# One decoder layer on eight cores: the tokens turned for each core, and the relative-position bias rows built from a short near part and a filled far part

## The chip, the cores and the metric

The kernel runs on the 8 cores of one Trainium2 chip, one launch, all data in fp32. Each core computes 64 of the 512 output tokens and nothing passes between cores. The metric is the device time in microseconds of the slowest core.

## What is computed

The reference is one hybrid decoder layer over 512 tokens of width 1024: an attention sub-layer with two head groups that share one input projection, then a SwiGLU network of hidden width 2816, each with modulation computed from a conditioning vector `c`.

```python
mod = silu(c) @ w_ada + b_ada                 # shift, scale, gate, twice
h = rmsnorm(x, g_mix) * (1 + sc_m) + sh_m
proj = h @ w_in                               # qa ka va qb kc vc ksl vsl kwn vwn gates
o_a = moba_attention(qa, ka, va, tab_a)       # 8 heads; with 512 tokens: all causal keys
o_b = nsa_attention(qb, k_cmp, v_cmp, ksl, vsl, kwn, vwn, gates, tab_b)
x = x + gt_m * (concat(o_a, o_b) @ w_out)
h2 = rmsnorm(x, g_ffn) * (1 + sc_f) + sh_f
x = x + gt_f * ((silu(h2 @ w_g) * (h2 @ w_u)) @ w_down)
```

The logits of the first group, and of the selected and the window branch of the second, get a bias `tab[head, bucket(query - key)]` with 32 buckets; from a distance of 128 on all keys are in the last bucket. Keys behind the query are masked. The compressed branch works on 31 overlapping blocks of 32 tokens (stride 16), for keys and for values, which pass a small two-layer network; a block counts for a query that stands at or behind its last token.

## The kernel before, in words

Every core projects keys and values of all 512 tokens and queries of its own 64. The engines' programs are written out by hand, with semaphores between them; no scheduler moves anything. SyncE issues almost all loads, in one fixed order.

**Start.** The transposed x comes in four loads `xs` of 8 x 576 columns in all: 512 tokens and the core's own 64 once more (`XW = SEQ + TOK`). ScalarE squares them (L457), VectorE adds up (L650, L653), TensorE sums over partitions (L965) and spreads the reciprocal roots (L973), and ScalarE copies them to `rsb` (L472, L473). On the side TensorE multiplies the bias table `rel` with a one-hot matrix `oneh` of 33 x 576, which differs from core to core (L958, L959). The result `bvs`, 16 heads x 576 distances, is written by ScalarE's DMA queue to a DRAM table `bias_by_distance` (L476), followed on the same queue by the loads `wgl` and `w2` (L477, L478), and then by ScalarE's first `hhi`.

**Phases 1 to 3.** The projections are done in three phases of 8 steps, one step for each 128 rows of the model width. The 24 weight tiles `wraw` (two slots lie in `KTb`) are split by ScalarE into `whi` (L468, `w_high`) and by VectorE into `wlo` (L683, `w_low`); h is split into `hhi` (L482) and `hlo` (L676), and the own tokens go to `ho` (L483). TensorE makes three passes over the halves (L987, L1008). Phase 1 gives the compressed branch's keys and values (banks 0 and 1, turned so that tokens are columns) and keys `ka`; phase 2 gives the second group's; phase 3 gives `va`. VectorE also adds up the later modulation (`late`, L698 and L701, tiles `ring_a`, `VA`, `biasb`), and SyncE issues each further tile of it only when VectorE has used an earlier one (L317). In phase 2 TensorE computes the queries (L998) and turns the keys (L1048), which ScalarE copies to `KTa` and `KTb` (`kT_out`, L520). In phase 3 it computes the compressed branch's hidden layer from `R` (`hidden`, L1130), which needs `qbd` (L789) too.

**GpSimd's queue.** After phase 1 it issues four moves SBUF to SBUF, `Kst<-kcE` (L419), which put even and odd tokens on the two halves of the partitions, then the two loads of `biasa` (L412, `bias_in(0)`), adds the position embedding into `R` (L429), and issues the two loads of `biasb` once 8 late tiles are used. Each of these loads has 64 partitions, one for each query, of 4 rows of 512 floats. Row i starts one float further on in `bias_by_distance`, so the rows overlap. From the end of phase 3 on it issues the first nine 1 MB loads of the network's weights (L440).

**Attention and the rest.** Twelve tiles of logits (4 of the first group with `biasa`, 8 with `biasb`) are biased and reduced by VectorE (L845), which reads the bias row backwards, exponentiated by ScalarE (L575), turned by TensorE (L1068) and multiplied with the values. Output projection (L1183), network (L1253, L1272) and output follow, while SyncE loads 1 MB tiles of weights into slots that come free.

```python
def w_high(w):
    act.wait_ge(*raw_sem(w))
    if w >= 2: act.wait_ge(s_pw, split_free(w))
    nc.scalar.activation(split(0, w), raw_slot(w), ACT.Copy).then_inc(s_whi, 1)
```

Of the kernel before, what the change touches and what calls it, by code (L numbers as in the profile page):

```python
# [39 lines left out]
NCMP = (SEQ - CL) // CS + 1  # L40
NC = 32
XW = SEQ + TOK
BVW = SEQ + TOK
# [15 lines left out]
N_COLS = C_VALID + 1  # L59
# [12 lines left out]
def layer(nc, xT, xo, cols, shc, oneh, rel, off, gain, ada_e, ada_l, wkv1, wkv2, wq, w1, wo, gu0, gu1, dn,  # L72
          wgl, w2, out):
    bvd = nc.dram_tensor("bias_by_distance", (16, BVW), F32, kind="Internal").ap()

    with ExitStack() as top:
# [21 lines left out]
        xst = sb("xst", [P, 2, 5])  # L98
# [8 lines left out]
        rsb = sb("rsb", [P, XW])  # L107
# [9 lines left out]
        with ExitStack() as c:  # L117
            buf4 = sb("buf4", [P, 4, XW], F32, c)
# [10 lines left out]
        top.enter_context(nc.sbuf_tensor("rest_of_buf4", [P, 4 * XW - 4 * HALF], F32))  # L129
# [29 lines left out]
        with ExitStack() as c:  # L159
            xs = sb("xs", [P, KD, XW], F32, c)  # L160
        with ExitStack() as c:
            kcE = sb("kcE", [P, 2, 2, 256], F32, c)
            Kst = sb("Kst", [P, 2, 2, 256], F32, c)
            R = sb("R", [P, 2, CL // 2, 2, NC], F32, c)
            hidn = sb("hidn", [P, 256], F32, c)
            hv = sb("hv", [P, 2, 2, 4, NC], F32, c)
            hk = sb("hk", [P, 2, 2 * NC], F32, c)
# [7 lines left out]
        onehS = KTa[0:33, 0:2, :].rearrange("p j n -> p (j n)")  # L175
        bvs = KTa[0:16, 2:4, :].rearrange("p j n -> p (j n)")
# [26 lines left out]
        s_bias = [sem(f"bias{i}_in") for i in range(2)]  # L203

        s_fp = [(sem(f"ffn{i}_in"), 16) for i in range(6)] + [(s_bias[0], 48), (s_bias[1], 48), (s_kstin, 80)]
# [12 lines left out]
        s_R, s_Rz, s_gelu, s_hT, s_hTe, s_kc, s_kce, s_kcs, s_kcst, s_kcn = map(  # L218
            sem, "R_built R_zero gelu_done hidT_psum hidT_evac kc_psum kc_evac kc_ss kc_std kc_normed".split())
# [183 lines left out]
        def _(pool):  # L403
# [17 lines left out]
            nc.gpsimd.memset(R[:, :, :, :, NCMP:NC], 0.0).then_inc(s_Rz, 1)  # L421
            pool.wait_ge(s_bvd, 16)
            bias_in(0)
            pool.wait_ge(s_kstin, 64)
            for kv in range(2):
                for g in range(2):
                    win = view(Kst[:, kv, g, :], [[1, CL // 2], [CS // 2, NCMP]])
                    pe_ = view(par[:, C_PE + 16 * kv:C_PE + 16 * kv + 16], [[1, CL // 2], [0, NCMP]])
                    nc.gpsimd.tensor_tensor(R[:, kv, :, g, 0:NCMP], win, pe_, ALU.add).then_inc(s_R, 1)  # L429

            pool.wait_ge(s_lc, 8)
            bias_in(1)
# [10 lines left out]
        def _(act):  # L443
# [15 lines left out]
            nc.scalar.activation(xst[:, 0, 0:4], ps[2][:, 0:4], ACT.Sqrt, bias=eps[:, :], scale=1.0 / D)  # L459
            nc.scalar.activation(xst[0:TOK, 0, 4:5], ps[2][0:TOK, 4:5], ACT.Sqrt, bias=eps[0:TOK, :], scale=1.0 / D  # L460
# [74 lines left out]
            w_high(KD + 7)  # L535
            act.wait_ge(s_qss, 1)
# [21 lines left out]
            w_high(2 * KD + 3)  # L558
            w_high(2 * KD + 4)
# [4 lines left out]
            act.wait_ge(s_used, I_C + 4)  # L564
            nc.scalar.activation(hidn[:, :], MISC[:, 0:256], ACT.Gelu_apprx_tanh).then_inc(s_gelu, 1)
# [71 lines left out]
        def _(dve):  # L637
# [22 lines left out]
            def prepare(kk):  # L660
# [15 lines left out]
                STT(hlo[:, kk, :], tb(kk)[:, 0:SEQ], sh[:, c_], hhi[:, kk, :].bitcast(F32), ALU.add, ALU.subtract  # L676
# [704 lines left out]
```

## Time and profile before

| | us |
|---|---|
| median of 2 runs | 285.67 (285.62 to 285.71) |
| the profiled execution | 279.26 |
| its span, slowest core (core 0) | 277.5 |
| spans of the eight cores | 273.4 to 277.5 |
| TensorE busy | 229.5 (83%) |
| VectorE busy | 123.5 (45%) |
| ScalarE busy | 79.7 (29%) |
| DMA moved | 86.27 MB, mean 311 GB/s |

The profiled execution is 1.8 us longer than the span of its slowest core; that is what lies around the first and the last instruction. Busy times count instructions at work, not those that wait. PE is TensorE, DVE VectorE, ACT ScalarE, POOL GpSimd; a name with a q is the engine's own sequencer, which issues transfers. DMA queue 0 is GpSimd's, 1 is SyncE's and 10 is ScalarE's. The granted clock is given as a share of full speed.

### The profile page before, as it was taken

To read this page: it belongs to the slowest core of one execution; us is meant where nothing else is said; L and a number is where in the kernel's file an instruction comes from. 1 tells how busy PE (TensorE), PEld (TensorE's weight loads), DVE (VectorE), ACT (ScalarE), POOL (GpSimd) and SP (SyncE) were. 2 spreads that over 40 slices of the span, in tenths; PEclk is the share of its full clock that TensorE was granted. 3 is DMA by queue.
4 is the path that set the end of the run, shared out by engine and by line. 5 is a ranking of instruction groups with operands and counts; after the bars stand their busy time and mean duration, and the time that the engine had idled before them with its cause. 6 is when DMAs were issued, how large, how long until landed. Compare 5 with 4: busy or idle time off the path is not lost.

```text
span 277.5 us, 3135 instructions; the slowest of 8 cores (273.4 to 277.5 us)
## 1 busy us (share of the span) xinstructions
PE 229.5 (83%) x1192; PEld 130.1 (47%) x1192; DVE 123.5 (45%) x228; ACT 79.7 (29%) x156; POOL 18.5 (7%) x31
## 2 busy tenths in 40 slices
PE   0357999999998699689999996896699999967652
PEld 0045677767754378456687663442233334312110
DVE  0535477778470845757474879832900000100002
ACT  1733123232730142334325745551300101000000
POOL 5000000000508000000002202000000000000000
PEclk9998699999999999779999999999589999999998
DMA  5999999999999999998999999999999999999961
GB/s 157 304 331 340 315 332 328 333 311 325 335 275 255 334 279 361 313 321 273 284 317 302 348 339 346 339 342 347 345 338 306 328 346 343 344 338 338 352 235 39
DMA packets 18799, 86.27 MB, mean 311 GB/s; under 512 B 2347, under 2 KB 2987, under 8 KB 12896
## 3 DMA queue, kind: packets, MB, share of 16 engines
q1 hardware_dynamic: 16024, 73.15, 80.6%
q0 software_dynamic: 2064, 12.06, 13.5%
q10 hardware_dynamic: 696, 0.87, 1.0%
q8 instruction: 9, 0.15, 0.2%
q14 instruction: 6, 0.05, 0.0%
HBM read 85.25 MB, written 0.30 MB: 308 GB/s over the span
## 4 chain that ended last, share of the span: by engine, by line
DMA 44%; PE 36%; DVE 9%; SPq 4%; issue 3%; ACT 3%; DVEq 0%
PE ps L1253 13%; DMA main<-dn_dram 12%; DMA wraw<-wkv_dram 10%; DMA ring_a<-ada_l_dram 9%; PE ps L987 8%; DMA VA<-ada_l_dram 7%; DMA KTb<-wkv_dram 6%; PE ps L1130 3%; PE ps L1183 3%; DVE acc_l L701 2%; PE ps L1059 1%; PE ps L1086 1%; PE ps L1272 1%; PE ps L1068 1%; SPq L328 1%
## 5 line engine op out<-in xcount | busy, mean ns | idle before, releaser
L987 PE MATMUL ps<-whi,hhi 128*128 128x512 f32 x96 | 40.6, 423 | 1.9 <-ACT VB L553 1.9
L987 PE MATMUL ps<-whi,hlo 128*128 128x512 f32 x96 | 38.6, 403 | 0.0
L987 PE MATMUL ps<-wlo,hhi 128*128 128x512 f32 x96 | 38.5, 401 | 0.0
L701 DVE SCALAR_TENSOR_TENSOR acc_l<-ring_a,silc,acc_l 128x1024 f32<-128x1024 f32 x24 | 30.7, 1281 | 7.0 <-DMA ring_a<-ada_l_dram 6.5
L683 DVE TENSOR_TENSOR wlo<-wraw,whi 128x512 fp32r<-128x512 f32 (+1 forms) x20 | 15.9, 795 | 20.9 <-ACT whi L468 20.9
L468 ACT ACTIVATE whi<-wraw 128x512 fp32r<-128x512 f32 (+1 forms) x20 | 14.3, 715 | 35.5 <-PE ps L987 20.1
L987 PEld LDWEIGHTS ps<-whi,hhi 128*128 128x128 f32 x96 | 18.4, 192 | 12.7 <-issue 6.5
L987 PEld LDWEIGHTS ps<-whi,hlo 128*128 128x128 f32 x96 | 18.6, 194 | 4.3
L987 PEld LDWEIGHTS ps<-wlo,hhi 128*128 128x128 f32 x96 | 18.5, 193 | 3.4
L925 DVE TENSOR_TENSOR actn<-ps,sil 128x512 f32<-128x512 f32 (+1 forms) x3 | 1.9, 647 | 38.6 <-ACT sil L630 38.6
L1253 PE MATMUL ps<-ringz,xof 128*64 128x512 f32 (+1 forms) x64 | 15.6, 643 | 0.7 <-ACT xof L623 0.7
L932 DVE TENSOR_TENSOR h<-ps,mod 128x256 f32<-128x256 f32 x2 | 0.8, 421 | 29.4 <-PE ps L1272 29.4
L1272 PE MATMUL ps<-main,actT 128*64 128x512 f32 x32 | 7.7, 605 | 5.6 <-DMA main<-dn_dram 5.6
L582 ACT ACTIVATE PT<-ps 128x512 f32<-128x512 f32 x12 | 7.1, 597 | 15.0 <-PE ps L1068 15.0
L1068 PE MATMUL ps<-shp,L 128*128 128x128 f32 x48 | 7.4, 281 | 4.4 <-DVE L L861 3.4
L1068 PEld LDWEIGHTS ps<-shp,L 128*128 128x128 f32 x48 | 5.3, 141 | 11.6 <-DVE L L861 7.3
L998 PE MATMUL ps<-main,ho 128*64 128x512 f32 x32 | 7.7, 604 | 3.6 <-DMA main<-wq_dram 3.5
L630 ACT ACTIVATE sil<-ps 128x512 f32<-128x512 f32 (+1 forms) x3 | 1.7, 561 | 30.7 <-PE ps L1253 30.7
L1130 PE MATMUL ps<-main,R 128*64 128x256 f32 x64 | 9.3, 442 | 1.3 <-DVE qbd L789 1.3
L947 PE MATMUL ps<-main,silc 128*32 128x256 f32 x128 | 9.5, 420 | 0.5 <-DVE sh L665 0.5
L482 ACT ACTIVATE hhi<-buf,sh 128x512 fp32r<-128x512 f32 x8 | 5.8, 724 | 14.2 <-DVE buf L673 14.2
L1253 PEld LDWEIGHTS ps<-ringz,xof 128*64 128x64 f32 x64 | 5.0, 158 | 10.1 <-issue 9.0
(187 smaller groups left out, 346.5 us busy)
## 6 DMA issues: line engine op xcount, KB each, us to landing
ring_a<-ada_l_dram SPq DMA_DIRECT2D x28, 512.0 KB, 14.5
main<-ada_e_dram SPq DMA_DIRECT2D x8, 1024.0 KB, 18.0
main<-wq_dram SPq DMA_DIRECT2D x4, 1024.0 KB, 24.9
main<-w_dram SPq DMA_DIRECT2D x4, 1024.0 KB, 24.8
main<-wo_dram SPq DMA_DIRECT2D x4, 1024.0 KB, 9.3
ringz<-gu_dram POOLq DMA_DIRECT2D x4, 1024.0 KB, 17.1
main<-gu_dram SPq DMA_DIRECT2D x4, 1024.0 KB, 23.6
main<-dn_dram SPq DMA_DIRECT2D x4, 1024.0 KB, 33.2
```

The source lines that it names most:

```text
L468: nc.scalar.activation(split(0, w), raw_slot(w), ACT.Copy).then_inc(s_whi, 1)
L582: nc.scalar.activation(PT[:, t % 8, :], T_BANK[t % 2][:, :], ACT.Copy).then_inc(s_PTe, 1)
L683: TT(split(1, w), raw_slot(w), split(0, w).bitcast(F32), ALU.subtract).then_inc(s_wlo, 1)
L701: ins = STT(acc_l[:, :], w_, s_, acc_l[:, :], ALU.mult, ALU.add)
L947: mm = MM(MISC[q:q + 32, 256:512], view(silc[:, k:k + 1], [[0, 32]]), main[:, main_slot(e), 256 * k:256 * k + 256], start=(k < 4), stop=(k ...
L987: mm = MM(bank[:, :], H[h][:, kk, P * t:P * t + P], split(p, w)[:, c0:c0 + 512], start=(kk == 0 and i == 0), stop=(kk == KD - 1 and i == 2))
L998: mm = MM(Q_BANK[64 * a:64 * a + 64, :], ho[:, kk, :], main[:, main_slot(I_Q + j), c:c + HALF], start=(kk == 0), stop=(kk == KD - 1))
L1068: mm = nc.tensor.transpose(T_BANK[t % 2][:, P * j:P * j + P], L[:, t % 4, P * j:P * j + P], ident)
L1130: mm = MM(MISC[64 * kv:64 * kv + 64, 0:256], R[:, kv, c, :, :].rearrange("p g n -> p (g n)"), main[:, main_slot(I_C + j), 512 * c4 + 256 * ...
L1183: mm = MM(O_BANK[64 * a:64 * a + 64, :], mixT[:, kk, :], main[:, main_slot(j), c:c + HALF], start=(kk == 0), stop=(kk == KD - 1))
L1253: mm = MM(ps[1 + 2 * (s % 2) + b][64 * a:64 * a + 64, 0:w], h2T[:, kk, :], f_slot(f)[:, c:c + w], start=(kk == 0), stop=(kk == KD - 1))
L1272: mm = MM(ps[0][64 * a:64 * a + 64, :], actT[:, i, :], f_slot(f)[:, c:c + HALF], start=(i == 0), stop=(i == N_HID - 1))
```

## The change

1. **Tokens turned.** Each core gets x rolled so that its own 64 tokens are the last 64 of 512. The 64 extra columns go, with the small instructions that served them, and `ho` is taken from the last columns. In each core's order the key blocks lie at distances that depend only on the place, so `oneh` is the same for all cores and only 256 columns wide. Blocks that lie behind the queries are hidden by one number each, in `par` (`C_BLK`). All 32 places of the compressed blocks are built, the one that would wrap around is masked, and `kcE` repeats 8 columns at its end.
2. **Biases interleaved.** `bias_by_distance` becomes (2, 2, 256, 4): half, group, distance, tile. TensorE makes it with distances on the partitions, and two DMA writes of ScalarE's queue put it down, 128 partitions x 4 pieces of 4 floats each. A load `near` takes one row of 192 x 4 floats (3 KB) for each of 64 partitions.
3. **ScalarE lays out.** `bias_fill(0)` and `bias_fill(1)` write `biasa` and `biasb`: four activations that fill columns 192 to 511 of each tile with the far bias and the hiding number, and three that lay out the near blocks from `near`. There is one `near` buffer, so the second load waits for the first fill (`bias_done`).
4. **Key moves.** `kcE` and `Kst` are ordered so that each partition sends one row of 528 floats, not two of 256.

```diff
-XW = SEQ + TOK
-BVW = SEQ + TOK
+OWN = slice(SEQ - TOK, SEQ)
+NEAR = MAX_DIST + TOK
+BVW = NEAR + TOK
+KW = SEQ // 2 + CL // 2 - CS // 2
...
-    bvd = nc.dram_tensor("bias_by_distance", (16, BVW), F32, kind="Internal").ap()
+    bvd = nc.dram_tensor("bias_by_distance", (2, 2, BVW, 4), F32, kind="Internal").ap()
...
-            def bias_in(q):
+            def near_in(q):
                 for a in range(2):
-                    pool.dma_start((biasa, biasb)[q][64 * a:64 * a + 64, :, :],
-                                   bass.AP(bvd.tensor, (8 * q + a) * BVW, [[1, TOK], [2 * BVW, 4], [1, SEQ]])
-                                   ).then_inc(s_bias[q], 16)
+                    pool.dma_start(near[64 * a:64 * a + 64, :, :],
+                                   bass.AP(bvd.tensor, (2 * a + q) * 4 * BVW, [[4, TOK], [1, 4 * NEAR]])
+                                   ).then_inc(s_nin, 16)
...
-                    pool.dma_start(Kst[64 * r:64 * r + 64, :, g, :], kcE[64 * g:64 * g + 64, :, r, :]
+                    pool.dma_start(Kst[64 * r:64 * r + 64, g, :, :], kcE[64 * g:64 * g + 64, r, :, :]
...
-            pool.wait_ge(s_lc, 8)
-            bias_in(1)
+            pool.wait_ge(s_bias, 1)
+            near_in(1)
...
-            act.dma_start(bvd, bvs[:, 0:BVW]).then_inc(s_bvd, 16)
+            for i in range(2):
+                act.dma_start(bvd[:, :, P * i:P * i + P, :].rearrange("a q e j -> e (a q) j"),
+                              bvs[:, 16 * i:16 * i + 16].rearrange("p (h j) -> p h j", j=4)).then_inc(s_bvd, 16)
...
+            def bias_fill(q):
+                b_ = (biasa, biasb)[q]
+                hide = lambda k: par[:, C_BLK + k:C_BLK + k + 1]
+                for j in range(4):
+                    nc.scalar.activation(b_[:, j, NEAR:SEQ].rearrange("p (b n) -> p b n", n=TOK),
+                                         view(hide(3), [[1, 5], [0, TOK]]), ACT.Identity,
+                                         bias=par[:, C_FAR + 4 * q + j:C_FAR + 4 * q + j + 1])
+                act.wait_ge(s_nin, 32 * (q + 1))
+                for k in range(3):
+                    i = nc.scalar.activation(b_[:, :, TOK * k:TOK * k + TOK],
+                                             view(near[:, TOK * k, 0:1], [[1, 4], [4, TOK]]), ACT.Identity,
+                                             bias=hide(k))
+                i.then_inc(s_bias, 1)
...
             kT_out(1)
             w_high(KD + 7)
+            bias_fill(0)
             act.wait_ge(s_qss, 1)
...
             w_high(2 * KD + 2)
             w_high(2 * KD + 3)
+            act.wait_ge(s_lc, 8)
+            bias_fill(1)
             w_high(2 * KD + 4)
```

ScalarE's program at the start, from the copy of `rsb` to the first `hhi`, of before:

```order
L472 ACTIVATE rsb<-ps 128x512 [waits xrs_psum]
L473 ACTIVATE rsb<-ps 128x64
L476 DMA bias_by_distance<-KTa 16x576 [waits bv_sbuf]
L477 DMA wglS<-wgl_dram 128x192
L478 DMA w2S<-w_dram 128x256
L482 ACTIVATE hhi<-buf,sh 128x512 [waits x_scaled]
```

The same place in the changed kernel:

```order
L478 ACTIVATE rsb<-ps 128x512 [waits xrs_psum]
L482 DMA bias_by_distance<-KTa 128x4x4 [waits bv_sbuf]
L482 DMA bias_by_distance<-KTa 128x4x4
L484 DMA wglS<-wgl_dram 128x192
L485 DMA w2S<-w_dram 128x256
L489 ACTIVATE hhi<-buf,sh 128x512 [waits x_scaled]
```

A DMA and an activation make room for a second DMA; both writes stand ahead of the two weight loads on this queue. Next, ScalarE in phase 2, from weight tile 15 (`wkv11_in`) to tile 17 (`wkv5_in`), of before:

```order
L468 ACTIVATE whi<-wraw 128x512 [waits w_used,wkv11_in]
L537 ACTIVATE small<-small,eps 128x8 [waits q_ss]
L520 ACTIVATE KTa<-ps 128x512 [waits bias_dram,kT_psum]
L468 ACTIVATE whi<-KTb 128x512 [waits w_used,wkv4_in]
L520 ACTIVATE KTa<-ps 128x512 [waits kT_psum]
L468 ACTIVATE whi<-KTb 128x512 [waits w_used,wkv5_in]
```

And of the changed kernel:

```order
L474 ACTIVATE whi<-wraw 128x512 [waits w_used,wkv11_in]
L538 ACTIVATE biasa<-par 128x320 x4
L543 ACTIVATE biasa<-near,par 128x4x64 [waits near_in]
L543 ACTIVATE biasa<-near,par 128x4x64 x2
L564 ACTIVATE small<-small,eps 128x8 [waits q_ss]
L530 ACTIVATE KTa<-ps 128x512 [waits bias_dram,kT_psum]
L474 ACTIVATE whi<-KTb 128x512 [waits w_used,wkv4_in]
L530 ACTIVATE KTa<-ps 128x512 [waits kT_psum]
L474 ACTIVATE whi<-KTb 128x512 [waits w_used,wkv5_in]
```

Seven activations stand ahead of the queries' square root (`small`) and all that follows on ScalarE. The second fill stands in the same way between tiles 19 and 20 in phase 3. On GpSimd, behind the key moves, before:

```order
L421 MEMSET R 128x64
L412 DMA biasa<-bias_by_distance 64x4x512 [waits bias_dram]
L412 DMA biasa<-bias_by_distance 64x4x512
L429 ISA
L429 TENSOR_TENSOR R<-Kst,par 128x16x31 [waits kcv_moved]
L429 TENSOR_TENSOR R<-Kst,par 128x16x31 x3
L412 DMA biasb<-bias_by_distance 64x4x512 [waits ada_l_added]
L412 DMA biasb<-bias_by_distance 64x4x512
```

And of the changed kernel:

```order
L420 DMA near<-bias_by_distance 64x768 [waits bias_dram]
L420 DMA near<-bias_by_distance 64x768
L436 ISA
L436 TENSOR_TENSOR R<-Kst,par 128x16x32 [waits kcv_moved]
L436 TENSOR_TENSOR R<-Kst,par 128x16x32 x3
L420 DMA near<-bias_by_distance 64x768 [waits bias_done]
L420 DMA near<-bias_by_distance 64x768
```

The loads keep their places; the last two wait for ScalarE's first fill, no longer for VectorE's late tiles.

## Rows read from the trace of the kernel before

**Rows 1.** Chain that ended last, shares by engine (the page).
```profile
DMA 44%; PE 36%; DVE 9%; SPq 4%; issue 3%; ACT 3%; DVEq 0%
```

**Rows 2.** Windows: busy us of PE, PEld, DVE, ACT, POOL; PEclk, DMA share, GB/s.
```profile
28.00:76.00 48.00, 47.99 (x278) 35.26 (x276) 32.57 (x52) 17.37 (x30) 3.85 (x7) 0.95 1.00 326
76.00:98.00 22.00, 18.38 (x105) 9.93 (x106) 11.50 (x16) 3.88 (x8) 6.34 (x6) 1.00 1.03 289
112.00:126.00 14.00, 10.78 (x46) 6.62 (x46) 9.83 (x18) 5.18 (x15) 0.00 (x0) 0.76 0.97 313
119.00:151.00 32.00, 32.00 (x177) 22.68 (x175) 18.97 (x31) 12.01 (x22) 0.03 (x1) 0.96 0.95 298
151.00:235.00 84.00, 74.32 (x367) 32.71 (x367) 35.39 (x81) 26.19 (x57) 4.84 (x9) 0.94 1.00 338
```

**Rows 3.** Waits of TensorE, 76 to 120 us: total, times, longest.
```profile
PE ps L998 <- DMA main<-wq_dram: 3.5, 2, 2.4
PE ps L987 <- ACT VB L553: 1.9, 1, 1.9
PE ps L1130 <- DVE qbd L789: 1.3, 1, 1.3
```

**Rows 4.** DMA queues, 75 to 104 us.
```profile
DMA packets 2296, 8.33 MB, mean 287 GB/s; under 512 B 304, under 2 KB 304, under 8 KB 1943
q1 hardware_dynamic: 1459, 5.58, 66.7%
q0 software_dynamic: 768, 2.62, 34.6%
```

**Rows 5.** DMA issues of the page: KB each, us to landing.
```profile
xs<-xT_dram SPq DMA_DIRECT2D x4, 576.0 KB, 8.9
biasa<-bias_by_distance POOLq DMA_DIRECT2D x2, 512.0 KB, 15.1
KTa<-oneh_dram ACTq DMA_DIRECT2D x1, 74.2 KB
bias_by_distance<-KTa ACTq DMA_DIRECT2D x1, 36.0 KB, 6.9
```

**Rows 6.** Timeline of ScalarE and its queue, 23 to 25 us.
```profile
23.20 0.32 ACTq L476 DMA_DIRECT2D bias_by_distance<-KTa  x1
24.07 0.57 ACTq L478 DMA_DIRECT2D w2S<-w_dram  x1
24.90 0.72 ACT L482 ACTIVATE hhi<-buf,sh 128x512 fp32r<-128x512 f32 x1 [1.00 <-DVE buf L673]
```

**Rows 7.** Landing of bias_by_distance (first) and w2S (second).
```profile
DMA to landing us min/median/max: 6.9/6.9/6.9
DMA to landing us min/median/max: 10.6/10.6/10.6
```

**Rows 8.** DMA queue 10 (ScalarE's), 7 to 14 us.
```profile
q10 hardware_dynamic: 2, 0.00, 0.1%
```

**Rows 9.** Timeline of SyncE's queue, 40 to 54 us.
```profile
40.65 0.59 SPq L317 DMA_DIRECT2D VA<-ada_l_dram  x1
49.72 4.83 SPq L317 DMA_DIRECT2D ring_a<-ada_l_dram  x1
```

**Rows 10.** Chain of waits, one transfer of SyncE's queue.
```profile
40.65 18.58 DMA VA<-ada_l_dram
```

**Rows 11.** Timeline of ScalarE, 107 to 128 us.
```profile
107.62 0.63 ACT L468 ACTIVATE whi<-KTb 128x512 fp32r<-128x512 f32 x1 [2.00 <-DMA KTb<-wkv_dram]
113.24 0.63 ACT L468 ACTIVATE whi<-KTb 128x512 fp32r<-128x512 f32 x1 [4.41 <-DMA KTb<-wkv_dram]
114.30 0.39 ACT L553 ACTIVATE VB<-ps 128x256 f32<-128x256 f32 x1
124.55 0.63 ACT L468 ACTIVATE whi<-wraw 128x512 fp32r<-128x512 f32 x1 [3.60 <-DMA wraw<-wkv_dram]
127.51 0.63 ACT L468 ACTIVATE whi<-wraw 128x512 fp32r<-128x512 f32 x1 [2.33 <-DMA wraw<-wkv_dram]
```

More of the change, by code:

```diff
@@ L159, in layer @@
         with ExitStack() as c:
-            xs = sb("xs", [P, KD, XW], F32, c)
+            xs = sb("xs", [P, KD, SEQ], F32, c)
         with ExitStack() as c:
-            kcE = sb("kcE", [P, 2, 2, 256], F32, c)
-            Kst = sb("Kst", [P, 2, 2, 256], F32, c)
+            kcE = sb("kcE", [P, 2, 2, KW], F32, c)
+            Kst = sb("Kst", [P, 2, 2, KW], F32, c)
             R = sb("R", [P, 2, CL // 2, 2, NC], F32, c)
+            with ExitStack() as n:
+                near = sb("near", [P, NEAR, 4], F32, n)
             hidn = sb("hidn", [P, 256], F32, c)
@@ L202, in layer @@
         s_ex = {k: [sem(f"ring{k}{i}_in") for i in range(n)] for k, n in (("z", 4), ("c", 2), ("m", 3), ("n", 3), ("a", 2))}
-        s_bias = [sem(f"bias{i}_in") for i in range(2)]
-        s_fp = [(sem(f"ffn{i}_in"), 16) for i in range(6)] + [(s_bias[0], 48), (s_bias[1], 48), (s_kstin, 80)]
+        s_nin, s_bias = sem("near_in"), sem("bias_done")
+        s_fp = [(sem(f"ffn{i}_in"), 16) for i in range(7)] + [(s_nin, 80), (s_kstin, 80)]
         s_out, s_last = sem("out_done"), sem("last_in")
@@ L481, in _ @@
                 s_ = sh[:, kk:kk + 1]
-                nc.scalar.activation(hhi[:, kk, :], tb(kk)[:, 0:SEQ], ACT.Identity, bias=s_).then_inc(s_hhi, 1)
-                nc.scalar.activation(ho[:, kk, :], tb(kk)[:, SEQ:XW], ACT.Identity, bias=s_)
+                nc.scalar.activation(hhi[:, kk, :], tb(kk), ACT.Identity, bias=s_).then_inc(s_hhi, 1)
+                nc.scalar.activation(ho[:, kk, :], tb(kk)[:, OWN], ACT.Identity, bias=s_)
                 w_high(kk + 1)
@@ L957, in _ @@
             pe.wait_ge(s_rel, 32)
-            MM(ps[0][0:16, :], relS, onehS[:, 0:512], start=True, stop=True)
-            MM(ps[1][0:16, 0:BVW - 512], relS, onehS[:, 512:BVW], start=True, stop=True).then_inc(s_bvp, 1)
+            for i in range(2):
+                mm = MM(ps[0][:, 16 * i:16 * i + 16], onehS[:, P * i:P * i + P], relS, start=True, stop=True)
+            mm.then_inc(s_bvp, 1)
             pe.wait_ge(s_eps, 1)
             pe.wait_ge(s_sqd, KD)
-            for i in range(5):
-                m = min(P, XW - P * i)
-                mm = MM(ps[2][0:m, i:i + 1], rsb[:, P * i:P * i + m], ones[:, 0:1], start=True, stop=True)
+            for i in range(4):
+                mm = MM(ps[2][:, i:i + 1], rsb[:, P * i:P * i + P], ones[:, 0:1], start=True, stop=True)
             mm.then_inc(s_ssp, 1)
@@ L970, in _ @@
             pe.wait_ge(s_xrec, 1)
-            for i in range(5):
-                m = min(P, XW - P * i)
-                mm = MM((ps[3] if i < 4 else ps[4])[:, P * (i % 4):P * (i % 4) + m],
-                        view(xst[0:m, 1, i:i + 1], [[0, P]]), ident[0:m, 0:m], start=True, stop=True)
+            for i in range(4):
+                mm = MM(ps[3][:, P * i:P * i + P], view(xst[:, 1, i:i + 1], [[0, P]]), ident, start=True, stop=True)
             mm.then_inc(s_rsp, 1)
@@ L1361 @@
     shared = {k: np.ascontiguousarray(v) for k, v in dict(
-        rel=rel, off=off, gain=gain, ada_e=ada_e, ada_l=ada_l, wkv1=wkv1, wkv2=wkv2, wq=wq, w1=w1, wo=wo, gu0=gu0, gu1=gu1,
+        oneh=buckets_by_distance(), rel=rel, off=off, gain=gain, ada_e=ada_e, ada_l=ada_l, wkv1=wkv1, wkv2=wkv2, wq=wq, w1=w1, wo=wo, gu0=gu0, gu1=gu1,
         dn=dn, wgl=wgl, w2=w2).items()}
@@ L1366 @@
         own = slice(TOK * core, TOK * core + TOK)
[L1367 removed]
+        shc, valid = shape_constants(core)
         mine = cols.copy()
         mine[:, C_VALID] = valid
+        blocks = (core + 8 - np.arange(8)) % 8
+        mine[:, C_BLK:C_BLK + 8] = np.where(blocks > core, NEG, 0.0)
         maps.append({f"{k}_dram": v for k, v in dict(
[L1371 to L1372 removed]
+            xT=np.ascontiguousarray(np.roll(xrows, -TOK * (core + 1), 2).reshape(P, 4, 2, SEQ).transpose(1, 0, 2, 3)),
+            xo=np.ascontiguousarray(folded(x[own])), cols=mine, shc=shc, **shared).items()})
     nc = _bacc.Bacc("TRN2", target_bir_lowering=False, num_devices=1)
```

75 lines of the change are left out of this document (36 added, 39 removed).

## The prediction

> **What bounds the kernel now.** I read the chain that ended last, then the windows by stage, then TensorE's waits, then the DMA queues of the stretch in which it waits. Transfers are 44% of the chain and TensorE is 36% [rows 1]: the two take turns. By stage [rows 2]: from 28 to 76 us the DMA engines are full and TensorE is busy 47.99 of 48 us, so neither leaves anything to the other. From 76 to 98 TensorE does 18.38 of 22 us, and from 112 to 126 it does 10.78 of 14. From 119 to 151 it is the bound (32.00 of 32, DMA share 0.95). From 151 on the DMA share is 1.00 again to almost the end, on weights that the change leaves alone. GpSimd starts these loads when TensorE ends phase 3. So what the change can give is how much earlier phase 3 starts, and behind that everything moves as a block.
>
> What TensorE waits for from 76 to 120 us [rows 3] is 3.5 us for the query weights, 1.9 for a bank that ScalarE empties and 1.3 for `qbd` on VectorE. The last two stand behind the landing of the weights `KTb` at 113.24, which ScalarE awaited for 4.41 us [rows 11]. Their sum of 6.7 us is the most that transfers alone can give back there. In this stretch the engines move badly: from 75 to 104 us 8.33 MB at 287 GB/s [rows 4], where the same engines carry plain weights at 326 to 338 in other stages [rows 2]; I reckon with 335. GpSimd's queue 0, with the key moves and the bias loads, takes 34.6% of those 29 us for 2.62 MB: 10.03 us of all 16 engines, 261 GB/s.
>
> **The change, part by part.** The sum is made in time of the profiled execution (279.26 us, of which 277.5 are the span and 1.8 lie around it). The median of the runs is 285.67, 6.4 above it, and I carry the difference over unchanged.
>
> Fewer bytes at the start. Each of four x loads goes from 576 KB to 512 KB [rows 5], and the one-hot table loses 320 of 576 columns on 33 rows (0.04 MB). That is 0.30 MB in all, at 335 GB/s 0.9 us. The squares, sums and scalings get 11% narrower and six small instructions go. I count them at nothing more: in phase 1 transfers and TensorE are level [rows 2], so TensorE starting earlier meets weights that come 0.9 us earlier. Sum so far -0.9.
>
> Fewer bias bytes. Four loads of 512 KB [rows 5] become four of 192 KB, 1.31 MB less. At queue 0's own rate of 261 GB/s this is 5.0 us; at 335 it is 3.9. I take 5.0, since the removed rows are of the kind that ran at 261. Sum -5.9.
>
> Less disturbance of the other queues. 8.33 MB at 335 GB/s would be 24.9 of the 29 us; 4.1 are lost. Queue 0's own part of it is 10.03 less 2.62/335, 2.2 us; the other 1.9 are lost by queue 1 beside it. Half of queue 0's bytes go (1.31 of 2.62), so I take 1.0 of the 1.9, between 0 and 1.9. The key moves change from 1 KB to 2 KB rows with 3% more bytes: nothing. Sum -6.9.
>
> The table of biases written in pieces. Today one write of 16 rows (36 KB). Now two writes of 128 partitions x 4 pieces of 16 bytes: 1,024 pieces, 64 for each of the 16 engines. The trace has no such piece. The nearest row is ScalarE's queue from 7 to 14 us: 2 packets of next to no bytes took 0.1% of 16 x 7 us, 0.056 us each [rows 8]. By it 64 pieces are 3.6 us of every engine. The other end is nothing, when pieces pass beside full packets, as the DMA share of 1.03 from 76 to 98 [rows 2] hints. It can't be a gain. I take the middle, +1.8. Sum -5.1.
>
> The Trainium skill ("DMA: Bandwidth & Descriptors", section Specifications) says that below 512 bytes the DMA engine does a read-modify-write. No run here shows a 16-byte piece yet. By that rule the sum would stand nearer to the upper end of this term, 1.8 us less gain; by the overlap in the row nearer to the lower end, 1.8 us more.
>
> ScalarE's fills. Each of the two is four activations of 128x320 and three of 128x256. The latter shape takes 0.39 us and 128x512 takes 0.63 [rows 11], so 128x320 is put at 0.45: 3.0 us a fill. The first stands behind the copy of weight tile 15, where ScalarE next idles 2.00 us and then 4.41 us for weights [rows 11]; the queries' square root and two key copies queue behind it and have until TensorE's own transposes some 5 us on. The second stands between the copies at 124.55 and 127.51, which waited 3.60 and 2.33 us for weights. The later copy starts at 125.2 + 3.0 = 128.2, 0.7 us late, while TensorE consumes tiles that were copied before and waits for nothing there [rows 2]. Both cost nothing; uncovered they would cost 3.0 us each. With weights 5 us earlier the first loses part of its cover, but TensorE, not ScalarE, then sets the pace. The wait for `near` costs nothing: the first load is issued where `biasa` is now, which took 15.1 us to land [rows 5], well ahead of its use. The second starts only once the first fill is done (about 100 us) and is used after 120.
>
> TensorE's clock. From 112 to 126 us, around its idle 3.2 us, it was granted 0.76 of full clock [rows 2]: the lower of its two levels for half of the time, and 24% of 10.8 busy us, 2.6, are at stake. About a third of the idle time goes there; I take -0.8, between -2.6 and 0. Sum -5.9, so 273.4 for the profiled execution and 285.7 - 5.9 = 279.8 us for the median.
>
> Does TensorE let this through? The need is 5.1 us; up to 119 it has the 6.7 us of waits and what its start gains. Yes, with about 1.5 to spare.
>
> **The rivals.**
> (A) ScalarE is held by its own DMA queue. It issues the two writes, then `wgl` and `w2`, then computes the first `hhi`, without which TensorE can't start phase 1. Today the issues run from 23.20 to 24.64 and `hhi` at 24.90 waits for VectorE [rows 6]. Per engine the queue held 1+1, 8+1 and 8+1 packets; now 33+33+9+9 = 84. SyncE's queue shows that a full queue blocks its issuer: the issue at 49.72 took 4.83 us against 0.59 for that at 40.65 [rows 9], while eight transfers of 8+1 packets (from the one at 40.65, landed at 59.2 [rows 10], to itself) were on their way, 72. The first of ScalarE's transfers landed at 30.1 and the last at 34.7 [rows 6, 7], 18 packets in 4.6 us, 0.26 each. With room for L packets ScalarE would be let go at about 30.1 + 0.26 x (82 - L). For L = 64 this is 34.8, `hhi` comes 9.9 us late; TensorE's 6.7 us of waits swallow the rest only in part: +3.2 us, 288.9, slower than before. It turns slower below L of about 77, and over 2% slower (5.7 us) below 54. For it: the held issue on SyncE. Against: that could be a limit on transfers (8), of which ScalarE has four.
> (B) Only bytes count, and pieces cost their full price: -0.9 - 3.9 + 3.6 = -1.2, 284.5 us. For it: the row of 0.056 us. Against it: 261 GB/s on queue 0.
> (C) The loads of `bias_by_distance`, overlapping rows of one small table, are what spoils the whole stretch, and pieces are free: all 4.1 us of loss, 3.9 and 0.9 of bytes, 8.9 in all, cut off by TensorE's 6.7 plus the earlier start of about 1, and the clock 0.8: -8.5, 277.2.
> (D) The change doesn't do what it says: the second fill is late because `near` is loaded twice through one buffer, so ScalarE holds all copies behind it. It would need a landing after 130 us, 30 us from its issue, where the slowest here was 15.1. Price up to 3 us: 282.8.
>
> **How the numbers follow.** Forecast 0.50, A 0.18, B 0.15, C 0.12, D 0.05. The forecast's own range is -8.0 to -3.5. The bound is 2%, 5.7 us, about what a measurement of this kernel can tell from no change. Faster by over 2%: half of the forecast's chance and a bit (0.29), all of C, a little of the rest: 0.44. Slower by over 2%: the deep end of A with a remainder for stalls that I don't see, 0.11. The rest, 0.45, is within 2%. The range reaches from C's 276.6 into A: 276.6 to 287.5.
>
> **What would show each step.** Right: queue 0 moves some 1.3 MB in 75 to 104 us at most at the share that its bytes ask, the rate there is over 300 GB/s, tile 17's copy starts near 108 instead of 113.24, phase 3 ends about 5 us earlier, and from there both profiles run in parallel. The bias write lands late, after about 45 us, and that harms nobody. Wrong: a DMA issue of ScalarE of several us near 23 and `hhi` after 27 (A); queue 10 taking over 3 us of all engines (B); a wait of ScalarE for `near`, or of TensorE for `whi` right behind a fill (D); a rate in that stretch still under 290. The prediction fails as a whole if phase 3 starts earlier and the end doesn't move.

## The result: no gain, and slower by 0.4%

| | us |
|---|---|
| before, median of 42 runs | 281.61 |
| changed, median of 43 runs | 281.37 |
| ratio, changed to before | 1.004 (95% interval 1.0027 to 1.0054) |
| forecast | 279.8, a ratio of 0.979 |

The medians include runs in a slower state of the chip, the ratio doesn't, so the ratio is the result. Its interval excludes 1: the change is slower by 0.4%, well within the 2%. In microseconds it is +1.1, where -5.9 was forecast.

The windows of the changed kernel by the stages of [rows 2] (columns as there; its slowest core is core 6):

```profile
28.00:76.00 48.00, 42.53 (x257) 31.36 (x256) 28.99 (x49) 12.94 (x24) 0.00 (x0) 1.00 0.99 283
76.00:98.00 22.00, 21.80 (x121) 13.35 (x121) 11.85 (x16) 8.17 (x18) 9.54 (x10) 1.00 1.03 327
112.00:126.00 14.00, 11.95 (x68) 8.26 (x68) 8.86 (x16) 5.26 (x16) 0.00 (x0) 1.00 1.00 317
119.00:151.00 32.00, 32.00 (x177) 22.64 (x174) 19.83 (x33) 17.34 (x30) 2.48 (x5) 1.00 0.93 292
151.00:235.00 84.00, 71.15 (x331) 30.11 (x331) 33.81 (x79) 23.26 (x53) 2.34 (x5) 0.90 0.99 337
```

The stretch that the change was about got better: from 76 to 98 us the rate is 327 GB/s where it was 289, and TensorE is busy 21.80 of 22 us where it was 18.38. But from 28 to 76, where nothing was to happen, the rate fell from 326 to 283 GB/s at nearly the same DMA share (1.00, then 0.99), and TensorE is busy 42.53 us where it was 47.99. 43 GB/s of 326 over 48 us are 6.3 us of transfer lost.

Behind phase 3 the two profiles don't move as a block. GpSimd issues its first four loads `ringz` when TensorE ends phase 3. These are that issue and the queues from there to the end of the span, on the slowest core, first before, then changed:

```profile
150.97 2.21 POOL L440 DMA_DIRECT2D ringz<-gu_dram  x4 [60.11 <-PE ps L987]
DMA packets 6985, 40.09 MB, mean 317 GB/s; under 512 B 816, under 2 KB 1072, under 8 KB 3632
```

```profile
148.52 2.17 POOL L447 DMA_DIRECT2D ringz<-gu_dram  x4 [38.99 <-PE ps L1015]
DMA packets 7192, 41.30 MB, mean 315 GB/s; under 512 B 836, under 2 KB 1092, under 8 KB 3729
```

On the slowest core phase 3 ended 2.4 us earlier than before, and the span ended 2.2 us later (279.7 against 277.5): 1.2 MB more were still to be moved. The part on why the prediction was wrong comes back to this.

The DMA queues in the slow stretch, 24 to 49 us, first of the kernel before, then of the changed one (packets, bytes and rate; then for each queue packets, MB and share of the 16 engines' time):

```profile
DMA packets 2050, 8.19 MB, mean 327 GB/s; under 512 B 244, under 2 KB 500, under 8 KB 1517
q1 hardware_dynamic: 1729, 7.90, 94.6%
q10 hardware_dynamic: 320, 0.27, 3.7%
```

```profile
DMA packets 2433, 5.84 MB, mean 234 GB/s; under 512 B 1199, under 2 KB 1325, under 8 KB 2057
q1 hardware_dynamic: 1243, 5.70, 93.2%
q10 hardware_dynamic: 1189, 0.12, 5.2%
```

ScalarE's queue 10 now carries 1,189 packets, nearly all 16-byte pieces, and its own share hardly grew. Queue 1's share didn't change either, but it moved 5.70 MB in it and not 7.90: one of its packets of 4.6 KB took 0.30 us of an engine (0.932 x 16 x 25 / 1243), where it took 0.22. So the pieces take little time themselves, and the other transfers beside them are slower by over a third. Against the 8.19 MB of before, 2.35 MB are missing, 7.2 us at 327 GB/s.

The bias loads behave as forecast: the rate from 75 to 104 us is over 300 GB/s, and queue 0 moves less than 1.3 MB, since the second `near` load is issued only at 108. Queues in that stretch, against [rows 4]:

```profile
DMA packets 2561, 9.29 MB, mean 320 GB/s; under 512 B 346, under 2 KB 346, under 8 KB 2047
q1 hardware_dynamic: 2127, 8.07, 86.2%
q0 software_dynamic: 288, 0.93, 11.9%
```

ScalarE at the start, against [rows 6] (start, duration, then the idle time in brackets):

```profile
20.35 1.19 ACTq L482 DMA_DIRECT2D bias_by_distance<-KTa  x2
21.57 0.76 ACTq L484 DMA_DIRECT2D wglS<-wgl_dram  x1
22.36 2.61 ACTq L485 DMA_DIRECT2D w2S<-w_dram  x1
25.01 0.72 ACT L489 ACTIVATE hhi<-buf,sh 128x512 fp32r<-128x512 f32 x1 [4.07 <-issue]
```

Rival A is there in small: the issue of `w2S` took 2.61 us where it took 0.57, and `hhi`, whose input was ready by 22.1, started at 25.01, as late as before the change. The start 2.9 us earlier, which the fewer columns had earned, was lost here. What that is worth is for the experiments.

ScalarE around its fills, against [rows 11]:

```profile
104.35 1.90 ACT L538 ACTIVATE biasa<-par 128x320 f32<-128x320 f32 x4
106.16 2.02 ACT L543 ACTIVATE biasa<-near,par 128x256 f32<-128x256 f32 x3
...
112.47 0.63 ACT L474 ACTIVATE whi<-KTb 128x512 fp32r<-128x512 f32 x1 [2.15 <-DMA KTb<-wkv_dram]
...
129.72 0.61 ACT L474 ACTIVATE whi<-wraw 128x512 fp32r<-128x512 f32 x1
```

A fill takes 3.9 us and not 3.0. Tile 17's copy starts at 112.47, 0.8 us before its old time and not 5 us.

### The profile page after: what moved, and what is told of

It reads as the page before. It is cut to its first block, busy times and chain, and to the rows that moved or that the text cites. A ratio compares the mean times of both kernels' runs of the same rounds, so it can differ in the third digit from the quotient of the medians.

```text
span 279.7 us, 3139 instructions; the slowest of 8 cores (274.7 to 279.7 us)
## 1 busy us (share of the span) xinstructions
PE 234.0 (84%) x1188; PEld 131.6 (47%) x1188; DVE 122.8 (44%) x226; ACT 86.1 (31%) x170; POOL 18.9 (7%) x30
## 4 chain that ended last, share of the span: by engine, by line
PE 44%; DMA 36%; DVE 8%; ACT 4%; SPq 3%; issue 3%; DVEq 0%; ACTq 0%
DMA ring_a<-ada_l_dram 15%; PE ps L1280 13%; PE ps L1015 12%; DMA main<-dn_dram 12%; DMA KTb<-wkv_dram 8%; PE ps L1026 3%; PE ps L1157 3%; PE ps L1210 3%; DVE acc_l L733 2%; DMA par<-cols_dram 2%; PE ps L1299 2%; DVE rsb L685 2%; PE ps L1114 1%; PE ps L1125 1%; SPq L341 1%
## 5 line engine op out<-in xcount | busy, mean ns | idle before, releaser
L1015 PE MATMUL ps<-whi,hhi 128*128 128x512 f32 x96 | 40.1, 418 | 0.0
L1015 PE MATMUL ps<-wlo,hhi 128*128 128x512 f32 x96 | 37.8, 393 | 0.0
L1015 PE MATMUL ps<-whi,hlo 128*128 128x512 f32 x96 | 37.7, 392 | 0.0
L715 DVE TENSOR_TENSOR wlo<-wraw,whi 128x512 fp32r<-128x512 f32 (+1 forms) x20 | 16.6, 830 | 16.4 <-ACT whi L474 16.3
L977 PE MATMUL ps<-main,silc 128*32 128x256 f32 x128 | 10.3, 446 | 5.9 <-DVE sh L697 5.9
L1299 PE MATMUL ps<-main,actT 128*64 128x512 f32 x32 | 9.3, 708 | 2.4 <-DMA main<-dn_dram 2.4
L1036 PE MATMUL ps<-hhi,whi 128*128 128x512 f32 x16 | 7.6, 475 | 3.3 <-DVE hlo L708 3.3
L1157 PE MATMUL ps<-main,R 128*64 128x256 f32 x64 | 7.8, 385 | 2.0 <-issue 2.0
```

The lines of the kernel that those rows point to most:

```text
L715: TT(split(1, w), raw_slot(w), split(0, w).bitcast(F32), ALU.subtract).then_inc(s_wlo, 1)
L977: mm = MM(MISC[q:q + 32, 256:512], view(silc[:, k:k + 1], [[0, 32]]), main[:, main_slot(e), 256 * k:256 * k + 256], start=(k < 4), stop=(k ...
L1015: mm = MM(bank[:, :], H[h][:, kk, P * t:P * t + P], split(p, w)[:, c0:c0 + 512], start=(kk == 0 and i == 0), stop=(kk == KD - 1 and i == 2))
L1036: mm = MM(ps[b][:, :], split(w, kk)[:, P * b:P * b + P], H[h][:, kk, :], start=(kk == 0 and i == 0), stop=(kk == KD - 1 and i == 2))
L1157: mm = MM(MISC[64 * kv:64 * kv + 64, 0:256], R[:, kv, c, :, :].rearrange("p g n -> p (g n)"), main[:, main_slot(I_C + j), 512 * c4 + 256 * ...
L1299: mm = MM(ps[0][64 * a:64 * a + 64, :], actT[:, i, :], f_slot(f)[:, c:c + HALF], start=(i == 0), stop=(i == N_HID - 1))
```

## The experiments

Two theories stood at the start. **Pieces:** the 1,024 pieces of 16 bytes slow all other transfers while they last, and that eats the gain of the shorter loads. **Hold:** ScalarE, held by its own full queue, starts phase 1 late, and the low rate is a consequence or has another cause. All ratios are to the kernel before on the same chip. Experiments 1 to 4 ran on one chip, 5 to 8 on a second and 9 to 11 on a third, so a comparison of, say, experiment 5 with experiment 1 is one of such ratios; differences in microseconds are differences of ratios times 278.

### 1. The table in rows

The same numbers, computed with (half, group) on four partitions, interleaved by VectorE and written as four rows of 4 KB. The first two new lines stand in a loop over j from 0 to 3, the copy in one over b from 0 to 1; the old write stood in one over i.

```diff
-mm = MM(ps[0][:, 16 * i:16 * i + 16], onehS[:, P * i:P * i + P], relS, start=True, stop=True)
+mm = MM(ps[j // 2][0:4, BVW * (j % 2):BVW * (j % 2) + BVW], view(relS, [[4, 4]], j), onehS[:, 0:BVW],
+        start=True, stop=True)
-nc.vector.tensor_copy(bvs, ps[0][:, 0:32])
+nc.vector.tensor_copy(view(bvs, [[1, 2], [4, BVW]], 2 * b), ps[b][0:4, :].rearrange("p (j e) -> p j e", j=2))
-act.dma_start(bvd[:, :, P * i:P * i + P, :].rearrange("a q e j -> e (a q) j"),
...
+act.dma_start(bvd.rearrange("a q e j -> (a q) (e j)"), bvs)
```

> The changed kernel with the same table written as 4 rows of 4 KB instead of 1,024 pieces of 16 bytes. Pieces theory (they slow all other queues while they last; 24 to 49 us carried 5.8 MB where 335 GB/s carry 8.4): the rate from 28 to 49 us returns to over 320 GB/s, ScalarE's first hhi comes by 23 us instead of 25.0, ratio to before 0.970 to 0.985. Rival, ScalarE is only held by its full queue and the slow stretch has another cause (narrower loads of x, or the shared order of loads): hhi by 23 us, the rate stays near 230 to 260 GB/s, ratio 0.995 to 1.00.

Measured: 272.27 against 277.92 us, ratio 0.980 (0.9776 to 0.9824). The queues from 24 to 49 us and the start of ScalarE:

```profile
DMA packets 2054, 8.34 MB, mean 334 GB/s; under 512 B 230, under 2 KB 486, under 8 KB 1515
```

```profile
21.15 0.45 ACTq L483 DMA_DIRECT2D w2S<-w_dram  x1
21.87 0.72 ACT L487 ACTIVATE hhi<-buf,sh 128x512 fp32r<-128x512 f32 x1 [1.15 <-DVE buf L703]
```

The rate is back, the hold is gone, and the kernel is 2.0% faster than before and 2.4% faster than the changed one (0.980 / 1.004). All that the change promised is in it except the pieces: that settles which part failed, not yet by which of the two ways.

### 2. The pieces added to the kernel before

```diff
             act.dma_start(bvd, bvs[:, 0:BVW]).then_inc(s_bvd, 16)
+            for i in range(2):
+                act.dma_start(extra[:, :, P * i:P * i + P, :].rearrange("a q e j -> e (a q) j"),
+                              par[:, 16 * i:16 * i + 16].rearrange("p (h j) -> p h j", j=4)).then_inc(s_xtr, 16)
```

> The kernel before with two further DMA writes of 128 x 4 pieces of 16 bytes to an unused DRAM tensor, behind its own table write. Pieces theory: the rate from 28 to 49 us falls to about 240 GB/s, w2S waits for room, the time grows by 5 to 8 us (ratio 1.018 to 1.028). Rival (only ScalarE's hold counts): 2 to 4 us (1.007 to 1.014). If pieces are harmless: 1.00.

Measured: ratio 1.0235 (1.0198 to 1.0273), 6.5 us, in the forecast of the pieces theory. ScalarE is held here too (the issue of `w2S` took 1.81 us); experiments 5 and 7 take the two apart. Queues from 24 to 49 us:

```profile
DMA packets 2519, 6.33 MB, mean 253 GB/s; under 512 B 1219, under 2 KB 1304, under 8 KB 2104
q1 hardware_dynamic: 1348, 6.19, 94.7%
```

The pieces cost the same (+6.5 us here, 0.024 x 278 = 6.7 us in the changed kernel) in a kernel that has nothing else of the change. Each piece stays a packet of its own there (1,219 packets under 512 bytes, 244 in the kernel before).

### 3. The pieces issued by GpSimd

The changed kernel, with another engine for the two writes.

```diff
-            act.wait_ge(s_bvs, 1)
-            for i in range(2):
-                act.dma_start(bvd[:, :, P * i:P * i + P, :].rearrange("a q e j -> e (a q) j"),
...
+            pool.wait_ge(s_bvs, 1)
+            for i in range(2):
+                pool.dma_start(bvd[:, :, P * i:P * i + P, :].rearrange("a q e j -> e (a q) j"),
...
             pool.wait_ge(s_ev1, 2)
```

> The changed kernel with the two piece writes issued by GpSimd's queue instead of ScalarE's. If the harm comes from the pieces themselves wherever they are issued, the rate between 24 and 50 us stays under 270 GB/s and only the hold of ScalarE goes: ratio to before 0.995 to 1.004. If it comes from each piece being a packet of its own on ScalarE's hardware queue (GpSimd's software queue joins short pieces into packets), the rate is over 310 GB/s and the ratio is like the table in rows, 0.97 to 0.985.

Measured: ratio 0.992 (0.9888 to 0.9949), between both forecasts. From 24 to 49 us the rate is 281 GB/s, also between the two. From 24 to 26 us, then from 26 to 30:

```profile
DMA packets 44, 0.17 MB, mean 85 GB/s; under 512 B 7, under 2 KB 13, under 8 KB 30
```

```profile
DMA packets 257, 0.78 MB, mean 196 GB/s; under 512 B 41, under 2 KB 139, under 8 KB 188
q1 hardware_dynamic: 131, 0.72, 96.4%
...
q0 software_dynamic: 55, 0.01, 2.3%
```

GpSimd's queue sends the pieces in few packets (64 on queue 0 from 24 to 49 us), and the slow stretch is over by 36 us rather than by 50. Within it the rate is as low or lower: 85 GB/s from 24 to 26 us, when the transfers nearly stop (in the changed kernel the lowest such stretch has 146, from 26 to 28), and 196 from 26 to 30. So the harm doesn't need a packet for each piece, nor a held ScalarE; about half of it stays (3.3 us over the table in rows).

### 4. A quarter of the bias bytes, in the kernel before

Only the first of the four rows of each load is read and used for all four tiles; the output then lacks the bias of the other heads.

```diff
-                    pool.dma_start((biasa, biasb)[q][64 * a:64 * a + 64, :, :],
-                                   bass.AP(bvd.tensor, (8 * q + a) * BVW, [[1, TOK], [2 * BVW, 4], [1, SEQ]])
+                    pool.dma_start((biasa, biasb)[q][64 * a:64 * a + 64, 0, :],
+                                   bass.AP(bvd.tensor, (8 * q + a) * BVW, [[1, TOK], [1, SEQ]])
```

> The kernel before with only the first of the four bias rows of each load, used for all four tiles (it leaves out three quarters of the bias bytes, 1.57 MB). At the 261 GB/s of queue 0 this is 6.0 us plus 1.2 of disturbance: ratio 0.973 to 0.98. At 335 GB/s it is 4.7 us: 0.983. If TensorE's own work takes over as the bound in phase 2 and 3, less than 4 us: above 0.986.

Measured: ratio 0.9776 (0.9743 to 0.9809), 6.2 us for 1.57 MB, 4.0 us for each MB. Queues from 75 to 104 us:

```profile
DMA packets 2471, 9.28 MB, mean 320 GB/s; under 512 B 366, under 2 KB 366, under 8 KB 1932
```

For the change's 1.31 MB this makes 5.2 us, between the bytes at 335 GB/s (3.9) and the sum of both bias terms of the prediction (6.0). Its interval reaches from 4.4 to 6.0 us. The gain is real and in its forecast.

### 5 to 7. Which property of the pieces harms

All three are the table in rows plus extra writes of the same source tile to an unused tensor: one write of 512 pieces of 16 bytes; two writes of 512 such pieces, each 512 bytes from the next; two writes of 512 pieces of 64 bytes that adjoin. The unused tensor `extra` is (4, 256, 4), (4, 256, 128) and (4, 256, 16), and i is 0 and 1. The targets of the three, in this order:

```diff
+act.dma_start(extra[:, 0:P, :].rearrange("h e j -> e h j"),
...
+act.dma_start(extra[:, P * i:P * i + P, 0:4].rearrange("h e j -> e h j"),
...
+act.dma_start(extra[:, P * i:P * i + P, :].rearrange("h e j -> e h j"),
...
```

> The version with the table in rows (ratio 0.980) plus one DMA write of 512 pieces of 16 bytes to an unused tensor, 32 for each engine: 33 + 1 + 1 + 9 + 9 packets on ScalarE's queue, too few to hold ScalarE. Theory, each piece costs the other transfers a fixed time: half of what 1,024 did to the rate (7.6 us lost from 24 to 49 us): 3 to 4 us, ratio 0.991 to 0.995, ScalarE's issues all under 0.8 us. Rival (the hold of ScalarE is the larger cost): under 1 us, ratio 0.980 to 0.984.

> The version with the table in rows plus two writes of 512 pieces of 16 bytes each, every piece 512 bytes from the next in DRAM. If pieces harm because neighbouring ones fall into the same short stretch of memory, the rate from 24 to 49 us stays over 320 GB/s and only ScalarE's hold costs: ratio 0.980 to 0.990. If each piece costs by itself, it is as bad as in the changed kernel: rate about 240 GB/s, ratio 1.00 to 1.01.

> The version with the table in rows plus two writes of 512 pieces of 64 bytes each (neighbours adjoin). If the number of pieces counts: as with 16 bytes, ratio 1.00 to 1.01, rate about 240 GB/s. If it is the partial write of a short stretch (pieces of 16 bytes share 64 bytes): the rate is over 320 GB/s, ratio 0.980 to 0.990.

Measured, ratios: 0.9924 (0.9897 to 0.9952), 0.9843 (0.9801 to 0.9886) and 0.9785 (0.9748 to 0.9822), where the table in rows alone has 0.980. The queues from 24 to 49 us, in this order:

```profile
DMA packets 2304, 7.05 MB, mean 282 GB/s; under 512 B 731, under 2 KB 987, under 8 KB 1853
```

```profile
DMA packets 2876, 7.43 MB, mean 297 GB/s; under 512 B 1259, under 2 KB 1515, under 8 KB 2382
```

```profile
DMA packets 3007, 7.93 MB, mean 317 GB/s; under 512 B 1277, under 2 KB 1533, under 8 KB 2497
```

Half of the pieces cost half: 3.4 us of the 6.7, with no hold (the issue of `w2S` took 0.62 us), so the harm goes with the count, as far as two points show. As many pieces as in the changed kernel, but apart, cost 1.2 us, which the intervals hardly tell from nothing, though the rate (297 GB/s, between the two forecasts) shows that some loss stays. As many pieces of 64 bytes cost nothing that can be measured. Neither the number of packets nor packets under 512 bytes as such are the cause then; 16-byte pieces that adjoin others are.

The third of these kernels also settles what the hold costs. Its start:

```profile
22.99 2.99 ACTq L488 DMA_DIRECT2D w2S<-w_dram  x1
26.03 0.72 ACT L492 ACTIVATE hhi<-buf,sh 128x512 fp32r<-128x512 f32 x1 [5.17 <-issue]
```

ScalarE is held longer than in the changed kernel, the first `hhi` comes at 26.03 and not at 21.87 as with the table in rows, and the time is the same. The late start isn't swallowed in phase 1, though: in the mean of the eight cores phase 3 ends at 142.9 us and not at 140.0, and what follows takes 125.9 us and not 128.6, as the table further down shows (the two kernels ran on different chips). A start 4.2 us later costs nothing in the end, because the transfers that it leaves time for are missing behind.

### 8. The fills done twice

The table in rows; each fill's activations are issued a second time after its last one has ended.

```diff
+                i.then_inc(s_f2, 1)
+                act.wait_ge(s_f2, q + 1)
...
                 i.then_inc(s_bias, 1)
```

> The version with the table in rows, with each of ScalarE's two fills done twice: 3.7 us more of ScalarE in phase 2 and in phase 3. If the fills have the cover that the prediction gave them (TensorE and the weights set the pace), one more costs under 1 us: ratio 0.980 to 0.984. If the fills are on the path, it costs 3.7 to 7.4 us: 0.993 to 1.006.

Measured: ratio 0.9927 (0.9901 to 0.9952), 3.5 us over the table in rows, at the lower edge of the forecast for fills on the path and far from the 1 us of the other. TensorE's largest new wait:

```profile
PE ps L1089 <- ACT KTa L529: 3.6, 1, 3.6
```

The second helping of the first fill (3.9 us) stands almost in full in TensorE's wait for a key copy behind it; behind the second fill no wait of TensorE appears. With the single fill no core has this wait. So the cover was there, but nearly used up in phase 2.

### 9. The first fill moved to an idle place

The table in rows, with this move.

```diff
             w_high(KD + 5)
+            bias_fill(0)
             kT_out(0)
...
             w_high(KD + 7)
-            bias_fill(0)
```

> The version with the table in rows, with the first fill moved ahead of the first key copy (kT_out(0)), where ScalarE idles about 6 us. If the single fill costs something where it stands now (it delays the queries' square root, VectorE waits 3.2 us for it and frees late tiles later): ratio 0.972 to 0.978. If its cover holds: the same as before the move, 0.978 to 0.983. If near lands too late there, ScalarE waits for it: above 0.983.

Measured: ratio 0.9836 (0.9792 to 0.988): not faster than where it stood (0.980), and not clearly slower. The single fill costs nothing that this move could give back. From 75 to 104 us this version has 291 GB/s and 1.33 MB on queue 0, since the second `near` load moves into this stretch; whether that is what it lost wasn't tried.

### 10. The key moves alone

The kernel before, with the changed layout of the keys and nothing else.

```diff
-                    pool.dma_start(Kst[64 * r:64 * r + 64, :, g, :], kcE[64 * g:64 * g + 64, :, r, :]
+                    pool.dma_start(Kst[64 * r:64 * r + 64, g, :, :], kcE[64 * g:64 * g + 64, r, :, :]
```

> The kernel before with the key moves alone changed: one row of 2 KB for each of 64 partitions instead of two of 1 KB, same bytes. The prediction's nothing: ratio 0.997 to 1.003. If 1 KB rows were part of the slow stretch: up to 1 us, 0.996.

Measured: ratio 1.0011 (0.9978 to 1.0045). Nothing, as forecast.

### 11. Pieces of 32 bytes

Neighbouring distances on one partition, so that each piece holds two of them.

```diff
-MM(ps[0][:, 16 * i:16 * i + 16], onehS[:, P * i:P * i + P], relS, start=True, stop=True)
+MM(ps[0][:, 16 * i:16 * i + 16], view(onehS, [[2, P]], i), relS, start=True, stop=True)
...
+            act.dma_start(bvd.rearrange("a q (p i) j -> p (a q) (i j)", i=2),
+                          bvs.rearrange("p (h k) -> p h k", k=8)).then_inc(s_bvd, 16)
```

> The changed kernel with neighbouring distances on one partition, so that the table is written in one DMA of 512 pieces of 32 bytes, two to each 64 bytes. If the harm comes with every piece smaller than 64 bytes that has a neighbour: half as many as in the changed kernel, so half of its harm, ratio 0.99 to 0.995, ScalarE not held. If 32 bytes is a full unit for the memory: like the table in rows, 0.978 to 0.983.

Measured: ratio 0.9812 (0.9762 to 0.9862). Queues from 24 to 49 us:

```profile
DMA packets 2542, 8.18 MB, mean 327 GB/s; under 512 B 750, under 2 KB 1006, under 8 KB 2015
```

512 pieces of 32 bytes are as good as rows; 512 of 16 bytes cost 3.4 us (experiment 5). My account by shared 64 bytes, with which I went in, falls: here two pieces share each 64 bytes too. What is left is a limit between 16 and 32 bytes for pieces that adjoin; the interval here is wide enough to hide a cost of up to 1.7 us. Whether the memory or the DMA engine sets the limit, and why pieces that lie apart harm less, isn't shown.

## Why the prediction was wrong

**The failed step is the price of the table in pieces.** I took the middle of 0 and 3.6 us, from the time that two nearly empty packets held an engine [rows 8]. It measured 6.7 us, outside my bounds: 4.9 of the 7.0 us between the forecast of -5.9 and the measured +1.1. A packet's own time was the wrong quantity: 1,072 packets of queue 10 from 28 to 49 us took 5.9% of 16 x 21 us, 0.018 each, and from 28 to 32 us, where only pieces pass, 2.5% of 16 x 4 us for 175 packets, 0.009 each. What counts is what a piece does to its neighbours, and for that the trace of before had no row. Its upper end should have been open. The rule of the Trainium skill that I set beside it ("DMA: Bandwidth & Descriptors", section Specifications: a read-modify-write below 512 bytes) pointed to the dearer side, and I gave it no rival of its own. No trace here shows a read-modify-write. As a line for the cost, 512 bytes doesn't hold here, and the measurement decides: adjoining pieces of 32 and 64 bytes, all below it, had no cost that stands clear of the noise, and those of 16 did.

**A second step failed: "behind that everything moves as a block".** It cost 2.0 us where it could be measured on one chip, about the size of the other 2.1. These are means over the eight cores of the profiled execution of each kernel; experiments 10 and 11 are of one chip:

| | phase 3 ends, us | time from there to the end, us | MB moved in it |
|---|---|---|---|
| before | 149.4 | 126.2 | 40.1 |
| changed | 149.1 | 128.8 | 40.9 |
| before, key moves changed (experiment 10) | 149.2 | 126.6 | 40.1 |
| pieces of 32 bytes (experiment 11) | 140.8 | 128.6 | 41.1 |
| before, a quarter of the bias bytes (experiment 4) | 142.1 | 125.7 | 40.0 |
| table in rows (experiment 1) | 140.0 | 128.6 | 41.1 |
| rows and pieces of 64 bytes (experiment 7) | 142.9 | 125.9 | 40.2 |

From experiment 10 to 11 phase 3 ends 8.4 us earlier, more than the 6.7 us of waits that the prediction called the most there, but the end comes only 6.4 us earlier. Behind phase 3 each of these kernels moves its bytes at 317 to 320 GB/s, and the time follows the bytes that are left: 40.0 to 40.2 MB take about 126 us, 40.9 to 41.1 take 129. With a quarter of the bias bytes no more was left, and the kernel did move as a block; with the table in rows 1 MB slid behind phase 3, and why it does isn't shown. So the transfers, more than the end of phase 3, set the time. The whole kernel moved 86.3 MB before and 84.7 after: 1.6 MB at 317 to 320 GB/s are 5.1 us, an estimate near the 5.6 that the table in rows gained. No run changed this part by itself, so the account of it is read from the profiles and not shown by an edit.

**Fewer bias bytes and less disturbance, -6.0.** Right in kind. By experiment 4 it is 5.2 us (4.4 to 6.0), so the two terms together were 0.8 too large, at the edge of the interval.

**Fewer bytes at the start, -0.9, and nothing for the earlier start.** By experiment 7 the time of the start is worth nothing in the end, though not for the reason given (level engines in phase 1). The bytes were not measured by themselves. The table in rows gives 5.6 us in all where the prediction's terms without pieces add up to 7.7. How the missing 2.1 divide among the bytes that slid behind phase 3, the bias term, x and the clock stays open.

**The clock, -0.8.** Not settled. The core whose profile is shown had full clock from 112 to 126 us after the change (1.00 where it was 0.76), but 0.90 from 151 to 235. The row was also no picture of all cores: from 112 to 126 us five of the eight had a granted clock of 1.00 before, six in the changed kernel and all eight with the table in rows.

**The fills.** Their time was too small by 0.9 us each (3.9), since those that read `near` took 0.67 us and not the 0.39 of a copy of the same size out of PSUM. Their cover held, with little left in phase 2 (experiments 8 and 9).

**The key moves, the waits for `near`.** Nothing, as said; experiment 10 and the profile, where no engine waits for `near`.

**Rival A** happened in mechanism: the queue held ScalarE, with 84 packets for each engine by the prediction's count, and not with 53 (experiment 5). It lasted 2.6 us, and its price was wrong in any case: a late start of phase 1 cost nothing in the end. **Rival B** counted bytes alone. Its 4.8 us for them come nearer to the 5.6 of the table in rows than my 7.7, but its 3.6 for the pieces was too low as well. **C and D** did not come. (C's own sum gives 277.2; the range cites it as 276.6.)

The sum by what was measured: -5.6 for all but the pieces, +6.7 for the pieces, +1.1, the ratio of 1.004. It closes by construction, since 6.7 is the difference of two ratios; what bears it out is the 6.5 of experiment 2.

## What to carry to other kernels

Price a transfer of tiny pieces by what it does to the transfers beside it, not by its own share: look at bytes per engine time of the other queues, and leave the upper end open if no row shows it. A layout that turns a long-row read into a short one can lose its bytes' worth in the write that prepares it: with 16-byte pieces that adjoin it did here, while building the table in rows, or with two neighbours to a partition (32 bytes), kept a gain of 2.0 or 1.9%. Where transfers set the pace to the end, as here, add up the bytes of the whole kernel before pricing the waits of one stage: a stage that ended 8.4 us earlier gave 6.4, since more was left to move behind it, and a start 4.2 us later cost nothing.

## What was unexpected of the hardware

- 1,024 writes of 16 bytes to neighbouring places in DRAM, 16 KB in all, lowered the rate of all other transfers from 327 to 234 GB/s for 25 us, and cost 6.5 to 6.7 us. Half as many cost 3.4.
- The same number 512 bytes apart cost 1.2 us, and of 64 bytes nothing that could be measured, nor did 512 of 32 bytes.
- Sent by GpSimd's queue, which packs them, they cost about half (3.3 us), in a shorter stretch, at 85 GB/s from 24 to 26 us and 196 from 26 to 30.
- The issue of `w2S` on ScalarE's queue took 1.8 to 3.0 us in four kernels with 84 to 86 packets for each engine on their way (counted from the writes and loads ahead of it and its own), and 0.62 us with 53.
